# Output product in three exactly split float32r passes, with a relaid weight ring and reordered first loads and late scores

**Trace summary.** One profiled execution on the slowest core, in us unless ns is written; L12 is line 12 of the kernel. 1 busy time (PEld: TensorE's weight loads), 2 busy tenths in 40 slices (PEclk: granted clock), 3 DMA queues, 4 the chain that ended last, 5 costly groups with the idle time before them and its releaser, 6 DMA issues.

```text
span 1158.7 us, 11999 instructions
## 1 busy us (share of the span) xinstructions
PE 1089.3 (94%) x5194; PEld 493.0 (43%) x5194; DVE 295.7 (26%) x674; ACT 202.6 (17%) x349; POOL 4.5 (0%) x11
## 2 busy tenths in 40 slices
PE   7999999999999999999999999999999999999897
PEld 5888888533333333333333333333333333333332
DVE  6656765231111111121111111111111111111112
ACT  4444553111111111111111111111111111101002
POOL 0000000000000000000000000000000000000000
PEclk9999999999999999999999999999999999999999
DMA  9745136999999999999999999999999999999995
GB/s 352 257 135 192 71 113 269 409 361 407 429 428 426 430 426 428 428 428 428 426 429 426 427 429 426 429 427 427 428 427 428 427 429 426 428 429 426 429 428 204
DMA packets 44713, 439.52 MB, mean 379 GB/s; under 512 B 3930, under 2 KB 5362, under 8 KB 20084
## 3 DMA queue, kind: packets, MB, share of 16 engines
q1 hardware_dynamic: 44644, 438.74, 90.9%
q10 hardware_dynamic: 16, 0.00, 0.0%
HBM read 437.68 MB, written 1.05 MB: 379 GB/s over the span
## 4 chain that ended last, share of the span: by engine, by line
PE 63%; DMA 32%; DVE 2%; issue 2%; ACT 1%; SPq 0%; POOL 0%; DVEq 0%; ACTq 0%
PE ps L941 37%; DMA wd<-in_w_up_dram 8%; DMA wu<-in_w_up_dram 7%; DMA attn<-in_w_down_dram 4%; DMA slot_xh<-in_w_up_dram 4%; DMA slot_wv<-in_w_up_dram 4%; PE ps L624 4%; DMA wg<-in_w_up_dram 4%; PE ps L963 3%; PE ps L872 3%; PE ps L822 2%; PE ps L662 2%; PE ps L687 2%; PE ps L654 2%; PE ps L928 1%
## 5 line engine op out<-in xcount | busy, mean ns | idle before, releaser
L1351 DVE TENSOR_SCALAR v_tok<-ps 128x512 f32<-128x512 f32 x32 | 22.1, 692 | 505.3 <-PE ps L941 505.3
L941 PE MATMUL ps<-wd,o_t 128*64 128x512 f32 x608 | 138.3, 596 | 9.7 <-DMA wd<-in_w_up_dram 3.1
L941 PE MATMUL ps<-wu,o_t 128*64 128x512 f32 x608 | 137.7, 602 | 8.9 <-DMA wu<-in_w_gate_dram 3.5
L941 PE MATMUL ps<-wg,o_t 128*64 128x512 f32 x608 | 135.8, 596 | 7.5 <-DMA wg<-in_w_gate_dram 2.3
L941 PEld LDWEIGHTS ps<-wu,o_t 128*64 128x64 f32 x608 | 44.3, 138 | 90.0 <-issue 78.5
L941 PEld LDWEIGHTS ps<-wd,o_t 128*64 128x64 f32 x608 | 43.2, 137 | 90.4 <-issue 77.0
L941 PEld LDWEIGHTS ps<-wg,o_t 128*64 128x64 f32 x608 | 43.2, 137 | 88.1 <-issue 77.3
L941 PE MATMUL ps<-attn,o_t 128*64 128x512 f32 x320 | 73.1, 598 | 6.8 <-ACT o_t L558 2.9
L941 PE MATMUL ps<-slot_wv,o_t 128*64 128x512 f32 x320 | 72.5, 594 | 4.5 <-DMA slot_wv<-in_w_gate_dram 3.4
L941 PE MATMUL ps<-slot_gt,o_t 128*64 128x512 f32 x304 | 69.4, 598 | 5.3 <-issue 2.2
L565 ACT ACTIVATE attn<-ps 64x512 f32<-64x512 f32 x60 | 35.5, 592 | 218.8 <-PE ps L941 218.1
(11 more groups left out here) (167 smaller groups left out, 1081.4 us busy)
## 6 DMA issues: line engine op xcount, KB each, us to landing
wg<-in_w_up_dram SPq DMA_DIRECT2D x14, 2048.0 KB, 38.9
wu<-in_w_gate_dram SPq DMA_DIRECT2D x14, 2048.0 KB, 44.4
wd<-in_w_up_dram SPq DMA_DIRECT2D x13, 2048.0 KB, 39.0
wd<-in_w_down_dram SPq DMA_DIRECT2D x13, 2048.0 KB, 42.7
wu<-in_w_down_dram SPq DMA_DIRECT2D x12, 2048.0 KB, 35.5
wd<-in_w_gate_dram SPq DMA_DIRECT2D x12, 2048.0 KB, 38.5
wg<-in_w_gate_dram SPq DMA_DIRECT2D x12, 2048.0 KB, 38.0
wu<-in_w_up_dram SPq DMA_DIRECT2D x12, 2048.0 KB, 37.1
```

The costliest lines, as they stand in the source:

```text
L941: mm = pe.matmul(ps[SLOTS * h:SLOTS * h + SLOTS, bank, :], lhs[:, k, :], ring[n % RING][:, r, 512 * h:512 * h + 512], start=(k == 0 and no ...
L1351: dve.tensor_scalar(g_act, ps[:, G, :], LIMIT, None, ALU.min).then_inc(g_ready, 1)
```

**Old kernel.**

| what | value |
|---|---|
| time, median of 3 runs | 1157.78 us (1157.35 to 1160.8) |
| the profiled execution's own time | 1160.92 us |
| its span | 1158.7 us |
| TensorE busy | 1089.3 us (94%) |
| VectorE, ScalarE busy | 295.7 us (26%), 202.6 us (17%) |
| DMA | 439.52 MB, 379 GB/s over the span |
| chain that ended last | PE 63%, DMA 32%, DVE 2%, issue 2%, ACT 1% |

**Task.**

```python
h = rmsnorm(x, ln_mix_g[l])
proj = h @ w_in[l]                      # 1024 x 5888
qa, ka, va, qb, kb, vb, ga, gb = jnp.split(proj, splits, axis=-1)
...
o_a = moba_attention(qa, ka, heads(va, N_HEADS_A))
o_b = dilated_attention(qb, kb, heads(vb, N_HEADS_B))
mix = (jax.nn.sigmoid(ga + b_gate_a[l]) * (o_a @ w_o_a[l])
       + jax.nn.sigmoid(gb + b_gate_b[l]) * (o_b @ w_o_b[l]))
x = x + mix @ w_out[l]
h = rmsnorm(x, ln_ffn_g[l])
x = x + moe_ffn(h, w_router[l], b_router[l], w_gate[l], ..., b_down[l])   # 32 experts, 3 x 1024 x 1024 each
...
return rmsnorm(x, ln_final_g)
```

**Patch.** The output product is split as the input product is: ScalarE writes the high parts of the mix and of the eight weight rows, VectorE subtracts to get the low parts, and TensorE takes three float32r passes. The first four of the eight k steps go row by row over all four output banks. The high rows 0 and 1 share their storage with rows 2 and 3, which wait until the first ones are used. The ring keeps ten slots, seven of them now neighbouring 16 KB slots over the earlier tiles, in another order and with other waits. The second token block is loaded before the first weight chunk, the constants in two parts, and the first chunk goes over both blocks pass by pass. The scores of the last three unit pairs are issued inside a gate tile instead of after it, and the row maxima that follow go ahead of a copy.

```diff
@@ ring and storage
+        pool = [nc.alloc_sbuf_tensor_at(f"pool{n}", [P, RUN, D], F32, offset=pool_at + n * RUN * D * 4) for n in range(7)]
...
+        wo_raw, wo_hi, wo_lo = wu[:, 2:8, :], as_rows(w_hi[:, 0:2]), as_rows(w_lo[:, 0:2])[:, 2:8, :]
+        wx_raw, wx_lo = wd, as_rows(w_lo[:, 2:4])
...
+        wx_hi = [wx_two[:, k % 2, :] for k in range(4)] + [wx_four[:, k, :] for k in range(4)]
...
-        ring += [t[:, 4 * j:4 * j + 4, :] for t in (wg, wu) for j in range(2)]
-        ring += [slot_gt, wd[:, 0:4, :], wd[:, 4:8, :], slot_xh]
+        ring = [pool[2]] + ring + [pool[0], pool[1], pool[3], pool[4], pool[5], slot_gt, pool[6]]
...
+        split_at = {k: n for n, k in enumerate((0, 1, 4, 2, 5, 3, 6, 7))}
@@ sync engine
-            sp.dma_start(cst[:], consts).then_inc(ld_cst, 16)
+            sp.dma_start(xs[:, 1, :], x_v[1]).then_inc(ld_x[1], 16)
+            sp.dma_start(cst[:, 0:P], consts[:, 0:P]).then_inc(ld_cst, 16)
             for q in range(PARTS):
                 sp.dma_start(slots[0][:, 2 * q:2 * q + 2, :], ...)
-            sp.dma_start(xs[:, 1, :], x_v[1]).then_inc(ld_x[1], 16)
+            sp.dma_start(cst[:, P:N_CONST], consts[:, P:N_CONST]).then_inc(ld_tables, 16)
...
+            piece(0, 0)
             sp.wait_ge(scored, N_UNITS // 2)
             sp.wait_ge(row_max, n_soft[N_UNITS])
-            piece(0, 0)
+            piece(1, 0)
             sp.wait_ge(pv_done, N_UNITS // 2)
-            piece(1, 0)
+            piece(2, 0)
             sp.wait_ge(oproj_done, KT)
-            for n in range(2, 6):
+            for n in range(3, 6):
                 piece(n, 0)
-            sp.wait_ge(mix_ready, KT)
+            sp.wait_ge(row_used, 2)
             piece(6, 1)
-            for h in range(2):
-                sp.wait_ge(wo_used, h + 1)
-                piece(7 + h, 1)
+            sp.wait_ge(wout_done, 2 * NB)
+            piece(7, 1)
+            piece(8, 1)
             sp.wait_ge(logit_done, NB)
             piece(9, 1)
@@ ScalarE
+            act.wait_ge(ld_x[1], 16)
+            act.activation(work[:, 1024:2048], xs[:, 1, :], ACT.Square, accum_out=stat[:, 1:2]).then_inc(sq_act, 1)
             for q in range(PARTS):
                 act.wait_ge(ld_first[q], 16)
                 split_hi(0, q)
-            act.wait_ge(ld_x[1], 16)
-            act.activation(work[:, 1024:2048], xs[:, 1, :], ACT.Square, accum_out=stat[:, 1:2]).then_inc(sq_act, 1)
...
+            def split_row(k):
+                act.activation(wx_hi[k], wx_raw[:, k, :], ACT.Copy).then_inc(wx_hi_ready, 1)
...
+            split_row(0)
+            split_row(1)
+            for m in range(KT):
+                act.wait_ge(mix_ready, m + 1)
+                act.activation(mix_hi[m], mix_t[:, m, :], ACT.Copy).then_inc(mix_hi_ready, 1)
+            act.wait_ge(ld_wout[1], 16)
+            split_row(4)
+            for k in (2, 3):
+                act.wait_ge(row_used, k - 1)
+                split_row(k)
+                if k == 2:
+                    split_row(5)
+            split_row(6)
+            split_row(7)
@@ TensorE
+            turn_input(0)
+            turn_input(1)
+            for b in range(NB):
+                for k in range(KT):
+                    ...
+                    pe.matmul(ps[:, PROJ[0][b], :], h_hi[:, b, k, :], w_hi[:, 0, k, :], start=(k == 0), stop=False)
+            for b in range(NB):
+                lo_by_hi(0, b, PROJ[0][b], CHUNK)
+            for k in range(KT):
+                ...
+                for b in range(NB):
+                    mm = pe.matmul(ps[:, PROJ[0][b], :], h_hi[:, b, k, :], w_lo[:, 0, k, :], start=False, stop=(k == KT - 1))
...
-                gate_tile(2 * q + 1)
                 if q + 1 in LATE:
+                    gate_tile(2 * q + 1, range(0, 3))
                     scores(q + 1)
+                    gate_tile(2 * q + 1, range(3, KT))
+                else:
+                    gate_tile(2 * q + 1)
...
-                    mm = pe.matmul(ps[:, 2 + 2 * b + h, :], mix_t[:, k, P * b:P * b + P],
-                                   wo[:, k, 512 * h:512 * h + 512], start=(k == 0), stop=(k == KT - 1))
...
+                        pe.wait_ge(mix_lo_ready, k + 1)
+                        pe.wait_ge(wx_lo_ready, split_at[k] + 1)
+                    pe.matmul(ps[:, bank, :], mix_hi[k][:, cut], wx_hi[k][:, half], start=(k == 0), stop=False)
+                    pe.matmul(ps[:, bank, :], mix_lo[:, k, cut], wx_hi[k][:, half], start=False, stop=False)
+                    mm = pe.matmul(ps[:, bank, :], mix_hi[k][:, cut], wx_lo[:, k, half], start=False, stop=(k == KT - 1))
...
-            low, high = range(0, 4), range(4, KT)
-            for b in range(NB):
-                for h in range(2):
-                    out_product(b, h, low)
+            high = range(4, KT)
+            for k in range(4):
+                for b in range(NB):
+                    for h in range(2):
+                        out_product(b, h, range(k, k + 1))
             out_product(0, 0, high)
@@ VectorE
+            for b in range(NB):
+                input_out(b)
+            for b in range(NB):
+                input_rest(b)
+            for q in range(PARTS):
+                split_lo(0, q)
...
                 for c, q in parts_after(u):
                     split_lo(c, q)
-                probs_out(u)
                 if u % 2 and u // 2 + 1 in LATE:
                     row_maxima(u + 2)
+                probs_out(u)
...
+            for m in range(KT):
+                mixed(m)
+                if m:
+                    mixed_lo(m - 1)
+                if m in (3, 5):
+                    split_row((m - 3) // 2)
+            mixed_lo(KT - 1)
+            for k in sorted(split_at, key=split_at.get)[2:]:
+                split_row(k)
```

More of the change, by code:

```diff
@@ L122, in layer @@
     with ctx:
+        pool_at = nc.sbuf_base + (-nc.sbuf_base) % 32
+        xn = sb("xn", [P, NB, D])
         wg_at = nc.sbuf_base + (-nc.sbuf_base) % 32
@@ L127, in layer @@
         wd = sb("wd", [P, KT, D])
+        ht_at = nc.sbuf_base + (-nc.sbuf_base) % 32
+        h_t = sb("h_t", [P, KT, SEQ])
+        pool = [nc.alloc_sbuf_tensor_at(f"pool{n}", [P, RUN, D], F32, offset=pool_at + n * RUN * D * 4) for n in range(7)]
         slots = [wu[:, 0:4, :], wu[:, 4:8, :], wd[:, 0:4, :], wd[:, 4:8, :]]
@@ L133, in layer, with as_rows @@
         w_lo = nc.alloc_sbuf_tensor_at("w_lo", [P, 4, KT, CHUNK], F32R, offset=wg_at + KT * D * 4)
[L134 to L138, removed]
+        def as_rows(t):
+            return t.rearrange("p s k c -> p (s k c)").rearrange("p (k n) -> p k n", n=D)
+        wo_raw, wo_hi, wo_lo = wu[:, 2:8, :], as_rows(w_hi[:, 0:2]), as_rows(w_lo[:, 0:2])[:, 2:8, :]
+        wx_raw, wx_lo = wd, as_rows(w_lo[:, 2:4])
         xs = sb("xs", [P, NB, D])
[L141 to L146, removed]
+        h_lo = nc.alloc_sbuf_tensor_at("h_lo", [P, NB, KT, P], F32R, offset=pool_at)
+        h_hi = nc.alloc_sbuf_tensor_at("h_hi", [P, NB, KT, P], F32R, offset=ht_at)
         o_hi, o_lo = [t[:].rearrange("p b k t -> p (b k t)").rearrange("p (k t) -> p k t", t=SEQ) for t in (h_hi, h_lo)]
+        attn_at = nc.sbuf_base + (-nc.sbuf_base) % 32
         attn = sb("attn", [P, 20 * SEQ + N_MASK])
@@ L154, in layer @@
         gates = sb("gates", [P, 2, KT, SEQ])
+        o_at = nc.sbuf_base + (-nc.sbuf_base) % 32
         o_t = sb("o_t", [P, 6, SEQ])
@@ L159, in layer @@
         slot_wv = nc.alloc_sbuf_tensor_at("slot_wv", [P, RUN, D], F32, offset=work_at + 2560 * 4)
-        slot_xh = nc.alloc_sbuf_tensor_at("slot_xh", [P, RUN, D], F32, offset=xn_at)
+        mix_lo = nc.alloc_sbuf_tensor_at("mix_lo", [P, KT, SEQ], F32R, offset=attn_at)
+        mix_ha = nc.alloc_sbuf_tensor_at("mix_ha", [P, 6, SEQ], F32R, offset=o_at)
+        mix_hb = nc.alloc_sbuf_tensor_at("mix_hb", [P, 2, SEQ], F32R, offset=attn_at + 24 * SEQ * 4)
+        mix_hi = [mix_ha[:, k, :] for k in range(6)] + [mix_hb[:, k, :] for k in range(2)]
+        wx_two = nc.alloc_sbuf_tensor_at("wx_two", [P, 2, D], F32R, offset=work_at + 512 * 4)
+        wx_four = nc.alloc_sbuf_tensor_at("wx_four", [P, RUN, D], F32R, offset=gates_at)
+        wx_hi = [wx_two[:, k % 2, :] for k in range(4)] + [wx_four[:, k, :] for k in range(4)]
+        mix_ab = [work[:, 0:512], v_tok[:, 1, 768:1280]]
         slot_gt = nc.alloc_sbuf_tensor_at("slot_gt", [P, RUN, D], F32, offset=gates_at)
@@ L234, in layer @@
         ld_x = [sem(f"ld_x{b}") for b in range(NB)]
+        ld_tables = sem("ld_tables")
         ld_mix, ld_cst, ld_msk, ld_rows, ld_small = sem("ld_mix"), sem("ld_cst"), sem("ld_msk"), sem("ld_rows"), sem("ld_small")
@@ L237, in layer @@
         ld_chunk = [sem(f"ld_chunk{s}") for s in range(4)]
-        ld_wo, ld_wout, ld_gfin, ld_bdn = sem("ld_wo"), sem("ld_wout"), sem("ld_gfin"), sem("ld_bdn")
+        ld_wo, ld_gfin, ld_bdn = sem("ld_wo"), sem("ld_gfin"), sem("ld_bdn")
+        ld_wout = [sem(f"ld_wout{h}") for h in range(2)]
```

(116 more changed lines are left out.)

**Effect.** New time over old: 0.9977, so close to no change.

Over 20 runs of each kernel the changed one takes 1155.59 us (1153.87 to 1157.09) and the one before 1157.96 us (1155.68 to 1160.8): a ratio of 0.9977, 95% interval 0.9969 to 0.9985. That is 2.4 us faster, where 8.5 us were forecast, and outside the forecast range. The two profiled executions lie further apart, 1160.92 and 1153.93 us: the first at the upper end of its kernel's runs, the second at the lower. So their spans (1158.7 and 1152.1 us) overstate the gain, and the traces are read for places and waits, the medians for the size.

The account below looks back on a forecast made before the run. Weight stream and TensorE's start on the experts jointly bound the end: 2.4 + 1 + 5.5 us start the experts about 9 us earlier; 3.4 us shift plus about 5 us of gaps end the stream about 8.5 earlier: 1149.3 us (1145.5 to 1154.5).

Parts of the forecast that it names:

- the late scores: Attention: scores of the last three unit pairs, issued inside a gate tile, fill short waits; estimated gain 1 us.
- First stage: Input loads and first chunk: last high part ends near 14.1 us, chunk 0 near 23.7 us; 2.4 us saved.
- Output product and ring: Three passes take 21.7 us, not about 27.5, TensorE saving 5.5 us; stream gains 3.4 us shift plus about 5 of gaps.
- The gap before pieces 7 and 8: Weight stream: these pieces wait for the whole output product, opening a new gap of about 6 us.
- old gaps: Weight stream at 192-198 and 238-246 us: about 4.6 and 3.5 us lost; third piece and earlier first used piece fill them.
- the forecast's other parts: Besides the late scores: 2.4 us saved on chunk 0 and 5.5 us on TensorE in the output product.
- The strongest way to end slower: Output product: shared rows make engines take turns, 40 us, holding pieces 7 to 9 back; 1166 us; slower: chance 0.05.

**Why the prediction was wrong.**

The forecast was 1149.3 us, 8.5 us faster, with the experts beginning on TensorE about 9 us earlier; measured were 1155.59 us, 2.4 us faster, and the experts began 3.8 us earlier in the traces.

**The main cause: the late scores, those of the last three unit pairs, issued inside a gate tile cost 3.6 us; the forecast gave them a gain of 1 us.** The changed kernel with the gate tile whole again, and nothing else undone, took 1151.47 us; with the scores left inside it and only VectorE's order undone it took 1155.03 us on the same chip. On the kernel before, the new order of the late scores alone cost 2.8 us (1.0 to 4.5). In the traces attention, from TensorE's first wait there to the end of the gate tiles, took 68.8 to 68.9 us with the gate tile whole and 71.4 to 71.5 us with the scores inside, so some 2.5 us are waits. The changed kernel's trace lost 1.2 us more there, with a granted clock of 0.79 at 150 to 158 us. That the rest of the 3.6 us is such drops fits the mean granted clock of the first two kernels named here (0.997 and 0.995 over six runs each), but no run shows it apart. The loss of 3.6 us in place of a gain of 1 us is 4.6 of the 6.1 us by which the forecast was too hopeful. The step that failed was "the late scores fill short waits in attention; I estimate 1 us". No row stood under it, and it looked at TensorE alone. Scores ahead of the gate tile's rest do come earlier, but they delay the end of the tile, and ScalarE takes its work in order: it stood idle for 4.77 us until the tile could be drained, then made the next high part, for which VectorE's low split waited 2.27 us ahead of the second row maximum. TensorE waited 1.85 us for the probabilities where it had waited 1.30 us before, and 0.84 us inside the gate tile where it had not waited. The Trainium skill, "TensorE: Matmul & The Clock Gate", section "Architectural detail: the array is 16× 32×32, not 1× 128×128", says that "ACT/DVE are strict FIFO"; the trace agrees, since the exponentials whose maximum was there by 144.1 us ran only at 146.47 us, behind the drain, the high split and a copy of attention's output.

**First stage: right in direction, its size open.** The forecast saved 2.4 us on chunk 0; its end moved from 26.1 to 22.7 us, because the last high part ended at 12.9 us, not at the 14.1 us assumed. But the old first stage ended chunk 0 at 24.5 us in another trace, so the saving between traces is 1.1 to 3.4 us. In the changed kernel none of it was left when the gate tiles ended (177.74 us against 177.33 us). Alone on the kernel before, that part moved the gate tiles 2.8 us forward and the time by 0.3 to 3.5 us.

**Output product and ring: right in the main.** The forecast was 5.5 us less on TensorE, where its own figures, 27.5 and 21.7 us, give 5.8, and 5.1 us at the end. The end of the product before (chain that ended last), then TensorE's wait in the product and the end of the product in the changed kernel (timeline):

```profile
226.57 1.80 PE ps L822 x4
204.62 0.47 PE L885 MATMUL ps<-wx_two,mix_ha 128*128 128x512 f32 x1 [0.98 <-DVE w_lo L1310]
224.12 0.39 PE L887 MATMUL ps<-w_lo,mix_hb 128*128 128x512 f32 x1
```

From the end of the mixer to the end of the whole product that is 224.5 - 198.2 = 26.3 us, against 228.4 - 197.7 = 30.7 us before: 4.4 us less, and 1.0 us of what is missing is a wait for the low part of weight row 2. At the end, the changed kernel with the old late order took 1152.07 us and the kernel before with only the new first stage 1157.04 us: 5.0 us between them. No run takes the product and the ring apart. The Trainium skill, "FP8 and Floating Point Precision", section "TensorE Precision Notes", counts four passes for a true float32 matmul; here one of 512 columns cost 27.5 / 32 = 0.86 us and a float32r one 0.226 us, 3.8 times less, which agrees to within 5%.

**The gap before pieces 7 and 8: right in size, misread in weight.** The forecast set 6 us for the new gap in the weight stream, the trace shows 6.5 us. Its sum was wrong: 4.6 and 3.5 us of old gaps closed, less 6 us, leave 2.1 us, where it put about 5, so by its own figures the stream ended only 5.5 us earlier and did not match TensorE. That this did no harm was luck: the prediction had the end follow both the weight stream and TensorE, and the end went with TensorE. In all eight kernels the span is the begin of the experts on TensorE plus 917.7 to 920.7 us, while that begin moved from 230.4 to 240.5 us. The ring has ten slots and a new piece needs a used one, so a stream that runs ahead stops when the ring is full: with piece 7 issued earlier the gap closed, but TensorE began 5.5 us later, the stream moved 67 GB/s for 8 us and the kernel took 1158.33 us. No run closes the gap with TensorE's begin unmoved.

**What is left.** With the late order's gain of 1 us taken out, the forecast's other parts sum to 7.5 us; the changed kernel with the gate tile whole is 6.5 to 7.4 us under the kernel before. The strongest way to end slower, engines taking turns on the shared rows, did not happen beyond that wait of 1.0 us.

**What to carry to other kernels.**

Before work is moved ahead inside an engine's order, follow what the delayed work releases: the engines that drain it take their own queues in order, and something urgent may stand behind it there. Where weights come through a ring and the transfer rate is near the consumer's, as here, look first at the time at which the consumer begins: bytes loaded early help only until the ring is full. Where two traces are compared, set them level at the start of a stage: here two executions with the same first stage came into attention 1.7 us apart. Give no gain to a step for which no row was read.

**What the runs showed of the hardware.**

The granted clock fell to half, from 2.4 to 1.2 GHz, for a few microseconds in all eight traces, at different places: at 258 to 262 us before, at 150 to 154 us in the changed kernel, right behind TensorE's wait of 1.85 us:

```profile
150.00:152.00 2.00, 2.00 (x18) 1.68 (x18) 2.00 (x2) 1.37 (x3) 0.00 (x0) 0.63 0.00 0
152.00:154.00 2.00, 2.00 (x12) 1.72 (x9) 1.60 (x4) 0.00 (x0) 0.00 (x0) 0.51 0.00 0
```

The longest drop, near 226 to 238 us with piece 7 earlier, came in a stretch of waits of under a microsecond between small matmuls (timeline of that kernel):

```profile
226.81 1.13 PE L666 MATMUL ps<-cst,xs 128*128 128x128 f32 x4 [0.67 <-DVE xs L1335]
228.79 1.91 PE L906 MATMUL ps<-w_rt,h_t 128*128 128x32 f32 x8 [0.59 <-DVE h_t L1346]
```

There its cost is part of the time: that kernel's mean granted clock was 0.993 over 12 runs, against 0.996 over 20 of the changed kernel. Among the changed kernel's runs those at 0.998 and above took 1153.9 to 1154.1 us, and those at 0.993 to 0.995 took 1155.4 to 1157.1 us. Waits as long stand in other places with no drop behind them (1.83 us in the kernel with only VectorE's order put back), so what sets one off is not settled here.
